# Output weights loaded in four parts, token loads spread, and a reordered output group in a hybrid convolution and linear-attention block

**Profile.** One profiled execution on the slowest core, in us unless ns is written; L12 is line 12 of the kernel. 1 busy time (PEld: TensorE's weight loads), 2 busy tenths in 40 slices (PEclk: granted clock), 3 DMA queues, 4 the chain that ended last, 5 costly groups with the idle time before them and its releaser, 6 DMA issues.

```text
span 2914.0 us, 53868 instructions; the slowest of 8 cores (2908.6 to 2914.0 us)
## 1 busy us (share of the span) xinstructions
PE 2833.8 (97%) x15980; PEld 1454.5 (50%) x15980; DVE 1994.9 (68%) x3101; ACT 1360.3 (47%) x2595; POOL 712.9 (24%) x1137
## 2 busy tenths in 40 slices
PE   6999998999999999999999999999999999999998
PEld 3555543444455555444446555444445655544443
DVE  4767663566767777766677778776667787766566
ACT  5767641232456664233256665323235666532222
POOL 3333222131122222222222222113113231211211
PEclk9999999999999999999999999999999999999999
DMA  7786547973653324475483222448356323244344
GB/s 188 129 141 120 109 88 187 245 209 116 180 137 79 82 66 106 132 227 149 130 216 86 73 75 72 127 146 256 109 158 180 82 68 75 72 145 143 130 121 150
DMA packets 349980, 386.54 MB, mean 133 GB/s; under 512 B 209136, under 2 KB 222960, under 8 KB 349184
## 3 DMA queue, kind: packets, MB, share of 16 engines
q1 hardware_dynamic: 336160, 357.72, 43.6%
q0 software_dynamic: 13536, 25.37, 6.3%
HBM read 298.70 MB, written 65.60 MB: 125 GB/s over the span
## 4 chain that ended last, share of the span: by engine, by line
PE 89%; DVE 4%; issue 3%; DMA 2%; ACT 1%; SPq 1%; DVEq 0%; POOL 0%; ACTq 0%; POOLq 0%
PE ps L479 89%; DVE sb_CS L505 1%; DVE sb_CS L509 1%; DMA sb_GR<-x 1%; SPq L536 1%; DMA sb_onT<-sb_ON 0%; DMA sb_W<-wsc 0%; ACT sb_AT L496 0%; DVE sb_GR L505 0%; ACT sb_CS L496 0%; DMA wsc<-sb_W 0%; DVE sb_onT L509 0%; DVE sb_G L505 0%; DVE sb_TF L509 0%; DVE sb_TB L509 0%
## 5 line engine op out<-in xcount | busy, mean ns | idle before, releaser
L479 PE MATMUL ps<-sb_uT,sb_W 128*128 128x512 bf16 (+2 forms) x7840 | 1633.0, 366 | 7.2 <-DMA sb_W<-wsc 5.4
L479 PEld LDWEIGHTS ps<-sb_uT,sb_W 128*128 128x128 bf16 (+1 forms) x7840 | 708.2, 98 | 814.9 <-issue 32.0
L496 ACT ACTIVATE sb_CS<-ps 128x512 f32<-128x512 f32 (+2 forms) x512 | 272.9, 538 | 656.5 <-PE ps L479 443.8
L505 DVE TENSOR_TENSOR sb_CS<-ps,sb_CS 128x512 f32<-128x512 f32 (+1 forms) x464 | 314.6, 688 | 241.4 <-PE ps L479 166.7
L479 PE MATMUL ps<-sb_GR 128*128 128x512 bf16 (+2 forms) x1792 | 348.0, 318 | 0.7 <-DVE sb_AT L523 0.6
L509 DVE SCALAR_TENSOR_TENSOR sb_CS<-sb_CS,sb_convw 128x512 f32<-128x512 bf16 x256 | 209.9, 824 | 94.3 <-ACT sb_CS L496 82.6
L514 POOL TENSOR_SCALAR sb_stat<-sb_stat 128x1 f32<-128x1 f32 (+1 forms) x257 | 76.5, 298 | 758.8 <-ACT sb_TB L496 371.7
L479 PE MATMUL ps<-sb_onT,sb_W 128*128 128x512 bf16 x1024 | 243.0, 381 | 12.1 <-DVE sb_onT L509 12.1
L479 PE MATMUL ps<-sb_V,sb_uT 128*128 128x256 bf16 x2048 | 238.1, 274 | 0.0
L479 PEld LDWEIGHTS ps<-sb_GR 128*128 128x128 bf16 x1792 | 163.8, 98 | 137.5 <-issue 1.7
L479 PEld LDWEIGHTS ps<-sb_V,sb_uT 128*128 128x128 bf16 x2048 | 200.4, 98 | 30.6 <-issue 0.7
(11 more groups left out here) (138 smaller groups left out, 3202.7 us busy)
## 6 DMA issues: line engine op xcount, KB each, us to landing
sb_W<-wsc SPq DMA_DIRECT2D x412, 256.0 KB, 2.7
sb_W<-wst SPq DMA_DIRECT2D x168, 256.0 KB, 2.9
sb_onT<-x SPq DMA_DIRECT2D x56, 512.0 KB, 5.7
sb_GR<-x SPq DMA_DIRECT2D x44, 512.0 KB, 6.0
sb_W<-w_all POOLq DMA_DIRECT2D x80, 256.0 KB, 6.4
wsc<-sb_W SPq DMA_DIRECT2D x80, 256.0 KB, 5.8
y<-sb_GR SPq DMA_DIRECT2D x36, 512.0 KB, 4.0
sb_ycT<-x SPq DMA_DIRECT2D x28, 512.0 KB, 5.4
```

What stands on the lines that cost most here:

```text
L479: S.add("pe", lambda e: e.matmul(out, lhsT=lhsT, rhs=rhs, start=start, stop=stop, skip_group_check=more), r, w, cost=max(0.025, free_n(rhs ...
L496: S.add("act", lambda e: e.activation(out=out, in_=in_, func=func, **kw), r, w, table=TABLE.get(func), cost=0.17 + 0.82e-3 * free_n(in_) + ...
L505: S.add(eng, lambda e: e.tensor_tensor(out=out, in0=a, in1=b, op=op), r, w, cost=ecost(eng, free_n(out), narrow(out, a, b)))
```

**Old kernel.**

| what | value |
|---|---|
| time, median of 3 runs | 2918.89 us |
| the profiled execution's own time | 2915.52 us |
| its span on core 5, the slowest | 2914.0 us |
| spans of the eight cores | 2908.6 to 2914.0 us |
| TensorE busy | 2833.8 us, 97% |
| VectorE (DVE) busy | 1994.9 us, 68% |
| ScalarE (ACT) busy | 1360.3 us, 47% |
| GpSimd (POOL) busy | 712.9 us, 24% |
| share of TensorE in the chain that ended last | 89% |
| moved by transfers | 386.54 MB, mean 133 GB/s |

**Reference program.**

```python
u = rms_norm(h, g_pre)
proj = jnp.einsum('bld,dn->bln', u, w_in)          # N_IN = 9248 columns
(c_b, c_c, c_x, c_z, q, k, v, r, lr_f, lr_b, m_a, m_b) = jnp.split(proj, ...)
# mixer A
y_conv = c_b * short_conv_centred(c_c * c_x, conv_w) * silu(c_z)
p_conv = y_conv @ w_out_c
# mixer B: gated linear attention in both directions, chunks of 64
o = rms_norm(o_f + o_b, gla_g)                      # per head
y_gla = o * silu(r)
p_gla = y_gla @ w_out_g
# merge, output projection, post-norm
merged = sigmoid(m_a) * p_conv + sigmoid(m_b) * p_gla
out = merged @ w_out
return h + rms_norm(out, g_post)
```

**Modification.** It does five things.

- The sums of `sums_w` are written to three pairs of buffers in AT in turn, where before they had one pair in CS (sd1, sd2). The plain stage's first gates therefore wait for the last use of AT by the attention.
- In the convolution's output group (`finy`), the sum for (0, 1) is formed at once, and its multiplication is put off until the sum for (1, 1) has been formed.
- DVE merges only channel block 7 (before: 6 and 7), POOL the others; the merge items of the seven-product stages depend on the oc items to match the new `finy`.
- The output weights are loaded as four parts of 512 KB, each after a gate of the first half's merge stage (mb of block 2, 3, 4, 5) and after the attention's last item X; before, one load of 2 MB after an earlier attention item O.
- Token tiles 1, 2 and 3 of the next sequence are loaded after convolution units 2, 3 and 4 of the second half; before, all four after the last og product of the first half.

```diff
@@ sums_w
-            S1, S2 = sd1(BF16, 0, 512), sd1(BF16, 512, 512)
-            S4, S3 = sd2(BF16, 0, 512), sd2(BF16, 512, 512)
+            turn = G.get("wst", 0) % 3
+            G["wst"] = G.get("wst", 0) + 1
+            tmp = [Buf("AT", turn * 4096 + z * 2048, 2048) for z in range(2)]
+            S1, S2 = tmp[0](BF16, 0, 512), tmp[0](BF16, 512, 512)
+            S4, S3 = tmp[1](BF16, 0, 512), tmp[1](BF16, 512, 512)
...
-            for z, bf in enumerate((sd1, sd2)):
+            for z, bf in enumerate(tmp):
                 ap, k = bf(BF16)
-                dma("sp", ssrc(pair, z), ap, k, [("wst", pair, z)], ("ws", pair < 8, z), 1 << 18)
+                dma("sp", ssrc(pair, z), ap, k, [("wst", pair, z)], ("ws", turn, z), 1 << 18)
@@ finy
                 tt("dve", s_ap, bk[0][:, 0:512], s_ap, ALU.add, bk[1] + s_k, s_k)
+                if (f, s) == (0, 1):
+                    G["late", d] = (s_ap, s_k)
+                    return
+                if (f, s) == (1, 1):
+                    l_ap, l_k = G.pop(("late", d))
+                    b_ap, b_k = ta[1](F32)
+                    stt(b_ap, b_ap, 1.0, l_ap, ALU.add, ALU.mult, l_k + b_k, b_k)
                 stt(a_ap, a_ap, 1.0, s_ap, ALU.add, ALU.mult, s_k + a_k, a_k)
@@ merge
-                tt("dve" if d > 5 else "pool", m_ap, t_ap, a_ap, ALU.add, t_k + a_k, m_k)
+                tt("dve" if d > 6 else "pool", m_ap, t_ap, a_ap, ALU.add, t_k + a_k, m_k)
@@ stage6, plain
-                                           [("mt", b, hh, d - 2, z) for z in range(2)] if d > 1 else [])
+                                           [("mt", b, hh, d - 2, z) for z in range(2)] if d > 1 else [("qm", 0, 3, 1, 1)])
@@ stage6, merge items of the seven-product stages
-                            [("og", b, hh, d + z, 1 - s), ("oc", b, hh, d + z, s if z == 0 else 1 - s)])
+                            [("og", b, hh, d + z, 1 - s), ("oc", b, hh) + {(0, 0): (d, 0), (0, 1): (d + 1, 0), (1, 1): (d + 1, 0), (1, 0): (d + 1, 1)}[z, s]])
@@ load_wo
-        def load_wo(b):
-            ap, k = woB(BF16)
-            dma("sp", ap, wsrc(wsc_d, ("wo", 0)), [("wsc", "wo", d) for d in range(8)], k, ("wo",), 1 << 21)
+        def load_wo(b, p):
+            ap, k = woB(BF16, p * 2048, 2048)
+            dma("sp", ap, wsrc(wsc_d, ("wo", 0))[:, p * 2048:(p + 1) * 2048], [("wsc", "wo", d) for d in (2 * p, 2 * p + 1)], k,
+                ("wo", p), 1 << 19)
...
-            put("LW", lambda b=b: load_wo(b), None, [("O", b, 3, 0, 7)])
+            for p in range(4):
+                put("LW", lambda b=b, p=p: load_wo(b, p), ("wo", b, p), [("O", b, 3, 0, 7), ("X", b, 3, 7), ("mb", b, 0, p + 2, 1)])
@@ stage7
-                tiles.append((lambda il=il: tile(il), ("t7",) + me, [("mt", b, hh, d, at(il) // 4) for d in range(8)]))
+                tiles.append((lambda il=il: tile(il), ("t7",) + me, [("mt", b, hh, d, at(il) // 4) for d in range(8)] + [("wo", b, p) for p in range(4)]))
@@ s0_items
-                    a.append(("og", b - 1, 0, 7, 1))
+                    a.append(("cb", (b - 1, 1, 1 + i), 1) if 1 <= i < 4 else ("og", b - 1, 0, 7, 1))
```

**Estimate beforehand.** The prediction took TensorE to bound the kernel where the change acts. From 2918.9 us it took 22.1 (12.1 + 2.4 + 5.4 + 2.2) and 4, and gave back 5: about 2898 us, range 2885 to 2917.

**Effect.** The edit saved 0.81% of the run time.

| what | before | after |
|---|---|---|
| time, median of 5 runs | 2918.82 us | 2895.03 us |
| ratio, with its 95% interval | | 0.9919, 0.9902 to 0.9936 |
| profiled execution's own time | 2915.52 us | 2895.14 us |
| its span, core 5 in both | 2914.0 us | 2893.6 us |
| median span of the eight cores | 2911.6 us | 2888.8 us |

What follows compares the result with a forecast made beforehand.

Steps and rivals of the forecast that it cites:

- The load ahead of the transposing transfer: Before the output stage: TensorE waits 12.1 us behind the output weights' single load; the four-part load with later gates removes this.
- The clock term of that wait: Matmuls behind the wait for the last head's transposed outputs: some 2.4 us lost at half clock, all to be won back.
- Splitting the load in four: Output weights' load: four parts with later gates were to take away the 12.1 us wait and its 2.4 us of half-clock loss.
- The spread token loads: Next sequence's token loads: spreading them ends a 5.4 us wait for a weight block and 2.2 us of slow matmuls behind it.
- The order of DVE's bank reads: Output group: reading both banks before multiplying, with sums in three buffers, may take half of 8.1 us of waits, 4 us.
- What was to be given back: First merge stage: the 2 MB move where transfers already fill 0.92 of the engines, so weight blocks come later at times; 5 us.
- The feared disturbance of the later merge stages: Strongest contrary case: first-use weights delayed 3 us per quarter, clock falls, later batches' merge stages disturbed too; kernel ends at 2930 us.

**Why the prediction was right, and which terms were off.**

The main cause has two halves of about the same size. TensorE, which is busy 97% of the time, lost 11.7 us less in the first merge stage and the output stage behind it, because the 2 MB load of the output weights no longer stood ahead of a small transposing transfer, and because four token loads no longer stood ahead of a weight block. It lost 10.5 us less behind that, with the seven later merge stages, in the main because DVE read a PSUM bank in time: seven stops of 1.24 us are gone there. Alone, the four-part load had a ratio of 0.9981, the token loads 0.9982, the output group 0.9964; these add up to 0.73%, and the whole change measured 0.81%. The forecast was 2898 us, a gain of 21; 2895.03 us were measured, from 2918.82, with a ratio of 0.9919 (0.9902 to 0.9936). That the sum came out within 3 us was in part luck: for the first stage the forecast had 22.1 us to win and 5 to give back, net 17.1, where 11.7 were measured, and for DVE's order 4 us, where 10.5 were.

- **The load ahead of the transposing transfer** was put at 12.1 us of waits and 2.4 us of half-clock matmuls, all to go. The mechanism is shown: with the load still one piece of 2 MB, but issued behind the last transposing transfer, and TensorE, DVE and ACT running the same instructions in the same order, the wait fell from 12.1 to 4.0 us. The size was off. In the kernel after, this transfer still takes 5.9 us to land, where it took 12.6 and the median is 2.5, and TensorE still stops for 3.4 us; what holds it up now was not tried. The Trainium skill, in "DMA: Bandwidth & Descriptors", section "Queues, rings and completion order", says that each DMA engine takes the descriptors of one queue in ring order; the trace agrees: the load, issued 0.4 us ahead, landed at 444.1 us and the transposing transfer at 445.0, and with the load issued behind it the transfer landed in 5.2 us.
- **The clock term of that wait did not come.** The 9 and 16 matmuls behind it took 4.00 and 4.26 us before and 4.00 and 4.63 us after. Over the eight cores, 6 to 14 matmuls ran at half clock behind the long stop before, and 6 to 14 behind the short one after, at 0.21 us lost by each. The step that failed is that the clock's loss was taken to vanish with the wait, while the wait was only shortened.
- **Splitting the load in four** was taken to be part of the cure. It wasn't: one late load gave 0.9978 (0.9962 to 0.9994), four parts 0.9981 (0.9968 to 0.9993). In its stage the late load won 7.4 us and the parts 5.4; the parts brought waits for first-use weights, up to 3.4 us on a core, and the late load none.
- **The spread token loads** were put at 5.4 + 2.2 = 7.6 us. Alone they removed the wait and left TensorE busy for all of 500 to 583 us at a clock of 1.00; the stage became 4.95 us shorter and the kernel 5.6 us faster. The mechanism was right. The term was read from core 5, where this stage did become 7.6 us shorter; the wait was 3.1 to 5.4 us long on the eight cores, and core 5 had the longest. (The 2.2 us for the clock were read a little high: nine matmuls at half clock, 1.9 us.)
- **The order of DVE's bank reads** was put at 4 us, half of the waits in the list, together with the three buffers for the sums. This is the term that was mis-sized most: with the change in the output group alone the kernel took 2907.2 us against 2916.9, so 9.7 us. The list of waits had the answer in its counts: 9.2 us in 12 waits with a longest of 1.1 us, of which seven are the same 1.08 us, one for each later merge stage. The change strikes exactly those. A look at one of them, at 1257.35 us, shows DVE doing merge, read, multiply, merge, read while TensorE waits for the second read. Changing the order alone removes all seven, and moving the merges alone leaves 0.22 us of each. The buffers for the sums were not tried by themselves.
- **What was to be given back**, 5 us in the crowded first merge stage, had the right sign but was too large. On core 5 it is 2.4 us of waiting for first-use weights and 16 matmuls at 5.30 us where 3.62 is usual, together 4.0 us; on the other seven cores it is 0 to 1.7 us. The feared disturbance of the later merge stages, up to 2930 us, did not come: they became shorter.

The halves of the group change do not add. With the order alone the kernel took 2902.9 us, with the merges moved alone 2913.0 us. Behind the first stage TensorE lost 18.8 and 27.3 us in stops, 33.1 before and 23.2 with both, so the differences are stops at other places, which the build-time scheduler moved: 3759 matmuls stand elsewhere in TensorE's order with the order alone. No run held the schedule fixed, and so which placement is worth the rest stays open.

**What to carry to other kernels.**

Where one engine is busy nearly all the time, read its waits by count as well as by sum: waits of one size, once per stage, are one place in the code, and a change there takes all of them. Measure what a stop costs from start to start of the matmuls around it, since the listed idle time falls short of it, here by 0.16 us each time. A large load that nobody needs soon belongs behind the small transfers that somebody is waiting for; its place in the queue was worth as much as its place and size together. When a wait is only shortened, don't book the clock that it costs. And read a wait on several cores before its full size goes into a sum: the slowest core showed the longest one.

**What was unexpected of the hardware.**

After a stop of 3.4 us, with 0.94 us more soon after, the granted clock was as low for as many matmuls as after a stop of 11.3 us: 8.63 us for 25 matmuls against 8.26 on core 5. With one late load, behind a stop of 3.0 us, the same 25 took 3.79 + 3.62 = 7.41 us on core 1. The difference is not one of kernels: within each of the three kernels (before, after, one late load) the number of matmuls at half clock behind this stop varied between cores, from 6 to 14 before, 6 to 14 after and 6 to 13 with the late load. So the cost of a short stop varied by over a microsecond between cores that run the same program, and one core can't tell two kernels apart by it. The Trainium skill, in "TensorE: Matmul & The Clock Gate", section "Wait — 56ns, not 53.3ns?", gives 426.7 ns from start to start of 512-column matmuls at the lower of the two clocks; nine in 4.00 us agree with it.
